# A hybrid diffusion block on one core: the inverted blocks are stored two weight tiles later, and the values are scaled on ScalarE instead of GpSimd

## The chip, the cores and the metric

The kernel runs on one core of a Trainium2 chip. The metric is device time in microseconds (us). The core has five engines with queues of their own: TensorE (PE in the rows; PEld is its weight load), VectorE (DVE), ScalarE (ACT), GpSimd (POOL) and SyncE (SP), which here only issues transfers. Each engine takes its instructions in the order in which they are written; between engines they wait for one another by semaphores.

## What is computed

One layer over 1024 latent tokens and 256 context tokens of width 1024: modulation, a token mixer, and a mixture of 16 experts. The change lies in the mixer, in its input projection and in what prepares the chunked DeltaNet scan behind it. Cut to that:

```
proj = einsum("btd,de->bte", h, w_in)
u = silu(conv(proj[..., :CONV_CH], conv_w, conv_b))        # depthwise 3x3 (latent), 1x3 (context)
q, k, v, xs, bs, cs = split(u)
k = k * rsqrt(sum(k * k) + EPS)                            # per head
...
# chunked: unit lower triangular solve of (I + lmat) against v * beta and k * beta * exp(G)
uw = triangular_solve(lmat + eye(CHUNK), rhs, lower=True, unit_diagonal=True)
```

The kernel doesn't normalise the keys themselves. Their norms go into the gates and into the values: each value row of a head is multiplied by a number from the key norm of that token and head (`irk`), before the scan.

## The kernel before

**Tiles of the projection.** `tiles` lists 28 tiles of 128 output columns, in this order: keys (tiles 0 to 3), B (4, 5), queries (6 to 9), C (10, 11), output gates (12 to 18), values (19 to 22), x (23 to 26), one last gate tile (27). `NM` is 28, `M_Z0` 12, `M_V0` 19, `DN_H` 4. Key, B, value and x tiles also have 256 context columns. The loops of all engines run over the tile number `m`:

- TensorE multiplies tile `m` (line 2007) and does small jobs between, among them transposes (lines 1965, 1969) of tiles whose SiLU is done.
- ScalarE first does the SiLU of tile `m - 1` (line 2189), then copies tile `m` from PSUM (lines 2083 and 2085; gates line 2099), then the results of the jobs (lines 2135, 2142).
- VectorE convolves the tile, a chain of nine accumulations (`conv`, lines 2363 to 2374). Four value tiles and the first x tile are also turned on VectorE (line 2373) instead of on TensorE; SP stores them to DRAM (`tokens_out`, line 1704) and loads them back with tokens on the partitions (`tokens_in`, line 1716, semaphore `v_in` for values).
- SP loads weight tile `m` into a ring of four buffers (line 1725); the load waits (`w_used`) until tile `m - 4` is used. In the same loop, so in the same queue, stand its other transfers.

**The blocks.** While the gate tiles are multiplied, VectorE inverts all 32x32 diagonal blocks of the triangular matrices at once (lines 2417 to 2450) and then raises `blk_dve` to 3. `batch_out` is SP's part: it waits for `blk_dve` and issues eight stores of the inverted blocks to `xy_dram` (lines 1695, 1696).

**The values.** When the convolution of tile 23 is done, GpSimd multiplies the four value tiles, 128x1280 each, by `irk` as soon as each has landed (line 785), and raises `zero` for each. Next in its queue it zeroes buffers of the scan (`AT`, `XY`, `W`: lines 788 to 794), and SP's first loads into them wait for `zero`. TensorE and VectorE wait for it before the scan too.

Of the kernel before, what the change touches and what calls it, by code (L numbers as in the profile page):

```python
# [5 lines left out]
P = 128  # L6
# [9 lines left out]
def hybrid_block(nc, x, c, ctx, c_ctx, ada_w, ada_b, norm_g, w_in, conv_w, conv_b, dn_A_log, dn_dt_bias,  # L16
# [47 lines left out]
    with ExitStack() as es:  # L64
# [359 lines left out]
        def pe_scan(pe):  # L424
# [34 lines left out]
            def block_vy(step):  # L459
                d, n = step  # L460
                if step == (1, 0):
                    pe.wait_ge(sem("zero"), 6 + DN_H)
                pe.wait_ge(sem("s_wq"), part(2, step, 1))
                in_region(d, (slice(0, P), slice(0, P)), W[d], Yd[d], W_R[d][0]).then_inc(sem("s_blk"), 1)

# [278 lines left out]
        def pool_scan(pool):  # L744
            p = nc.gpsimd

            def with_eg(step):
                d, n = step
                t = tile_of(step)
                pool.wait_ge(sem(f"ld_kg{d}"), 16 * n)  # L750
                if lat(step):
                    if nl(step) > 0:
                        pool.wait_ge(sem("s_op"), turn(d, nl(step)))
                    p.tensor_tensor(qgT[d], qT[:, :, cols(t)], kgT[d], ALU.mult).then_inc(sem("s_qg"), 1)
                    pool.wait_ge(sem("s_qg"), turn(d, nl(step) + 1))
                p.tensor_tensor(kgT[d], kT[:, :, cols(t)], kgT[d], ALU.mult).then_inc(sem("s_kg"), 1)

            def decayed_hs(step):
                d, n = step
                t = tile_of(step)  # L760
                if lat(step):
                    pool.wait_ge(sem("s_fs"), turn(d, nl(step) + 1))
                pool.wait_ge(sem("s_hs"), turn(d, n))
                p.tensor_tensor(hs[d], hs[d], bc(eGt[:, t, d, SM], SSM_P), ALU.mult).then_inc(sem("s_hg"), 1)

            def query_e(step):
                d, n = step
                pool.wait_ge(sem(f"ld_qk{d}"), 16 * (nl(step) + 1))
                pool.wait_ge(sem("s_ee"), turn(d, n + 1))
                p.tensor_tensor(QE[d], QE[d], e_of(step), ALU.mult).then_inc(sem("s_qe"), 1)  # L770

            def tail_x(step):
                d, n = step
                t = tile_of(step)
                if n > 0:
                    pool.wait_ge(sem("s_ts"), turn(d, n))
                p.tensor_tensor(xw[d], heads(xtok[:, t, :], SSM_H), bc(wtail[:, t, d, SM], SSM_P), ALU.mult)\
                    .then_inc(sem("s_xw"), 1)


            pool.wait_ge(sem("conv"), n_conv(M_V0 + DN_H + 1))
            for i in range(DN_H):
                pool.wait_ge(sem("v_in"), 16 * (i + 1))
                v_ = vtok[:, :, i * P:(i + 1) * P]
                p.tensor_tensor(v_, v_, bc(irk[:, :, i], P), ALU.mult).then_inc(sem("zero"), 1)
            pool.wait_ge(sem("w_used"), NM - 1)
            for d in range(2):
                p.memset(flat(AT[d]), 0.0).then_inc(sem("zero"), 1)
            pool.wait_ge(sem("w_used"), NM)
            p.memset(flat(XY[0]), 0.0).then_inc(sem("zero"), 1)  # L790
            pool.wait_ge(sem("conv"), n_conv(NM))
            p.memset(flat(XY[1]), 0.0).then_inc(sem("zero"), 1)
            pool.wait_ge(sem("w_used"), NM + 1)
            p.memset(W[1][:, :, 0:BL], 0.0).then_inc(sem("zero"), 1)
            pool.wait_ge(sem("aux_used"), N_AUX)
            pool.wait_ge(sem("xy_out"), 128)
            pool.wait_ge(sem("loaded"), 16 * 12)
            for s in range(-2, 2 * NS):
                own = steps[s] if s >= 0 else None
                nxt = steps[s + 1] if -1 <= s < 2 * NS - 1 else None  # L800
                two = steps[s + 2] if s + 2 < 2 * NS else None
                if lat(nxt):
                    query_e(nxt)
                if nxt and nxt[1] > 0:
                    with_eg(nxt)
                if own and 0 < own[1] < LAST:
                    decayed_hs(own)
                if nxt and nxt[1] < LAST:
                    tail_x(nxt)

        def sp_scan(sp_, last_in):
# [64 lines left out]
            load_e(steps[0])  # L876
            load_e(steps[1])
            last_in()
            sp_.wait_ge(sem("zero"), 3 + DN_H)
            load_at(steps[0])  # L880
            load_at(steps[1])
            sp_.wait_ge(sem("xy_out"), 128)
            sp_.wait_ge(sem("zero"), 4 + DN_H)
            load_xy(steps[0])
            sp_.wait_ge(sem("zero"), 5 + DN_H)
            load_xy(steps[1])
            sp_.wait_ge(sem("w_used"), NM + 1)
            sp_.wait_ge(sem("aux_used"), N_AUX)
# [768 lines left out]
        def _(sp_):  # L1657
# [62 lines left out]
            for m in range(NM):  # L1720
                s = (m + 1) % NW
                if m + 1 >= NW:
                    sp_.wait_ge(sem("w_used"), max(2, m + 1 - NW + 1))
                col = tiles[m][0]
                sp_.dma_start(wring[s], w_k[:, :, col:col + P]).then_inc(sem(f"w_in{s}"), 16)
                if m == 0:
                    gate_load()
                if m == NW - 2:
                    sp_.dma_start(rw[:], rw_k).then_inc(sem("taps_in"), 16)

                mj = m - 4
                for kind, i, part in (jobs[mj] if mj >= 0 else []):
                    if kind == "grow" and i == 0:
                        sp_.wait_ge(sem("aux_used"), AUX[(kind, i, part)] + 1)
                        for k, dst in enumerate((g_dram, eg_dram)):
                            for half in range(2):
                                sp_.dma_start(dst[half * 120:(half + 1) * 120], gst[:, (2 * k + half) * P:(2 * k + half + 1) * P])\
                                    .then_inc(sem("g_out"), 16)
                    elif kind == "grow":
                        sp_.wait_ge(sem("aux_used"), AUX[(kind, i, part)] + 1)  # L1740
                        sp_.dma_start(bd_dram.rearrange("w r p -> r w p"), bst.rearrange("r (w p) -> r w p", w=2))\
                            .then_inc(sem("g_out"), 16)
                    elif kind == "ktok" and part == len(XG) - 1:
                        sp_.wait_ge(sem("aux_used"), AUX[(kind, i, part)] + 1)
                        sp_.dma_start(kt_dram[:, :, cols(i)].rearrange("t p c -> p t c"), kst[i % 2])\
                            .then_inc(sem(f"turned_out{i % 2}"), 16)
                    elif kind == "kk":
                        sp_.wait_ge(sem("aux_used"), AUX[(kind, i, part)] + 1)
                        st = staged((kind, i, part))[0]
                        sp_.dma_start(kk_dram[i], stage[st]).then_inc(sem(f"stg_out{st}"), 16)  # L1750
                        for b in range(NB):
                            rows = slice(BL * b, BL * (b + 1))
                            sp_.dma_start(kb_dram[i, :, b].rearrange("h (j i) -> j h i", i=BL),
                                          heads(stage[st])[rows, :, rows]).then_inc(sem(f"stg_out{st}"), 16)
                if m == M_K3 + 11:
                    batch_loads()
                if m == M_Z0 + 7:
                    batch_out()
                if m - 5 in BY_DVE:
                    j = BY_DVE.index(m - 5)  # L1760
                    tokens_out(j)
                    if j > 0:
                        tokens_in(j - 1)
# [81 lines left out]
        def _(pe):  # L1845
# [172 lines left out]
            pe.wait_ge(sem("pfree"), NM)  # L2018
            pe.wait_ge(sem("aux_used"), N_AUX)
            pe.wait_ge(sem("loaded"), 16 * 12)  # L2020
            pe.wait_ge(sem("zero"), 1 + DN_H)
            pe_scan(pe)
            pe_tail(pe)

# [2 lines left out]
        def _(act):  # L2027
# [79 lines left out]
            def take_jobs(m):  # L2107
                for job in jobs[m]:
# [62 lines left out]
                    if kind == "kn" and i == 0:  # L2171
                        act.wait_ge(sem("aux_used"), aux + 1)
                        a(rk2, lnr, ACT.Exp, scale=-1.0)
                        a(irk, lnr, ACT.Exp, scale=0.5).then_inc(sem("lnb"), 1)

            for m in range(NM + 1):
                if m == NM - 1:
                    for step in steps[:2]:
                        decay(act, step)
                if m >= 1 and is_conv(m - 1):  # L2180
# [7 lines left out]
                    bcol = vcols[:, V_CB + col // P:V_CB + col // P + 1]  # L2188
                    ins = a(dst, cacc[n_conv(mm) % 2][:, 0:w], ACT.Silu, bias=bcol)  # L2189
                    if kind in ("k", "q"):  # L2190
                        ins.then_inc(sem("silu_kq"), 1)
                        act.wait_ge(sem("silu_kq"), n_kq(mm) + 1)
                        ins = a(ctmp[:, 0:w], dst, ACT.Square)
                    ins.then_inc(sem("silu"), 1)
                if m == 1:
# [9 lines left out]
                    take_jobs(m)  # L2205
                if m == 1:
                    gates_second()
                if m == M_Z0 + 1:
                    act.wait_ge(sem("blk_dve"), 1)
                    a(yo_f, yo_f, ACT.Exp).then_inc(sem("g_act"), 1)  # L2210
# [6 lines left out]
        def _(dve):  # L2217
# [240 lines left out]
                        mask_dn(dve, step)  # L2458
                conv(m)
            dve.wait_ge(sem("loaded"), 16 * 12)  # L2460
            dve.wait_ge(sem("zero"), 1 + DN_H)
            dve_scan(dve, link)
            dve_tail(dve, link)

# [18 lines left out]
```

## Time and profile before

| | us |
|---|---|
| median of 3 runs (lowest, highest) | 1360.34 (1360.0, 1365.95) |
| span of the profiled execution, first to last instruction | 1356.6 |
| TensorE matmul busy | 1233.9 (91%) |
| VectorE busy | 765.7 (56%) |
| ScalarE busy | 429.7 (32%) |
| GpSimd busy | 225.3 (17%) |

The profiled execution's own time isn't listed apart from its span; the median of the runs is 3.7 us above the span. The projection runs to about 550 us, the scan from there to about 752 us, then the output projection and the experts. Busy shares are averages over these stages; the change is in the last third of the projection.

### The profile page before, as it was taken

The page shows a single profiled execution, that of the slowest core. Times are in us where ns is not written, and L with a number is a line of the kernel's source. Part 1 is how long each engine was busy: PE and PEld are TensorE (multiplying, and loading weights), DVE is VectorE, ACT ScalarE, POOL GpSimd, SP SyncE. Part 2 cuts the span into 40 slices and gives each one's busy share as a digit, 9 for nine tenths or more (in the row PEclk, how much of TensorE's full clock was granted, in tenths as well). Part 3 has the DMA queues.
Part 4 walks back from the last instruction along what each step waited for, and adds up shares of the span by engine and source line. Part 5 has one row for each costly group of instructions (what it writes and reads, how often), then busy time and mean ns, then how long its engine had stood idle before and what let it go on. Part 6 is the DMA issues. An engine that isn't in the chain of part 4 may idle for free.

```text
span 1356.6 us, 14715 instructions
## 1 busy us (share of the span) xinstructions
PE 1233.9 (91%) x5488; PEld 717.2 (53%) x5488; DVE 765.7 (56%) x1113; ACT 429.7 (32%) x1109; POOL 225.3 (17%) x204
## 2 busy tenths in 40 slices
PE   5999999999989999899999779991599999999992
PEld 3555555455445555689999534441344444444441
DVE  5299889887925888389898457647500101010106
ACT  6333242313111112578877335531011010101113
POOL 0300000010000021266667000000101111010112
PEclk9999999999999999899999989995699999999996
DMA  9923444552142433466766735527389999999967
GB/s 364 282 78 111 130 151 139 147 164 85 45 145 58 88 80 82 106 197 208 231 221 193 279 139 187 186 78 287 116 309 330 338 334 339 338 329 343 323 223 198
DMA packets 206164, 270.69 MB, mean 200 GB/s; under 512 B 73685, under 2 KB 122830, under 8 KB 206094
## 3 DMA queue, kind: packets, MB, share of 16 engines
q1 hardware_dynamic: 186182, 212.54, 48.0%
q0 software_dynamic: 13840, 50.86, 12.2%
q10 hardware_dynamic: 6072, 6.35, 1.4%
q8 instruction: 44, 0.72, 0.2%
q14 instruction: 26, 0.21, 0.1%
HBM read 217.75 MB, written 51.97 MB: 199 GB/s over the span
## 4 chain that ended last, share of the span: by engine, by line
PE 78%; DVE 11%; DMA 5%; SPq 2%; ACT 2%; issue 1%; POOLq 0%; ACTq 0%; DVEq 0%
PE ps L2007 23%; PE ps L1193 16%; PE ps L1216 8%; PE ps L1150 8%; PE ps L448 5%; PE ps L429 4%; DMA arena<-ada_w 2%; DVE arena L2445 2%; DVE arena L2374 2%; DVE arena L2443 2%; DMA arena<-w_in 1%; PE ps L1906 1%; PE ps L522 1%; PE ps L495 1%; DMA scan_dram<-arena 1%
## 5 line engine op out<-in xcount | busy, mean ns | idle before, releaser
L2007 PE MATMUL ps<-arena 128*128 128x512 f32 (+1 forms) x1072 | 425.2, 555 | 5.1 <-DMA arena<-w_in 5.1
L2007 PEld LDWEIGHTS ps<-arena 128*128 128x128 f32 x1072 | 202.2, 191 | 205.5 <-issue 195.2
L1193 PE MATMUL ps<-arena 128*128 128x512 f32 x512 | 226.9, 597 | 1.4 <-ACT arena L1338 1.4
L2374 DVE SCALAR_TENSOR_TENSOR arena<-arena,taps 128x1024 f32<-128x1024 f32 x160 | 207.3, 1296 | 5.5
L1193 PEld LDWEIGHTS ps<-arena 128*128 128x128 f32 x512 | 96.7, 192 | 116.6 <-issue 114.8
L1525 DVE TENSOR_TENSOR arena<-arena,ps 128x512 f32<-128x512 f32 x16 | 11.0, 687 | 223.2 <-PE ps L1193 223.2
L1150 PE MATMUL ps<-arena 128*128 128x512 f32 x256 | 116.7, 604 | 1.3 <-DMA arena<-w_out 1.3
L1216 PE MATMUL ps<-arena 128*128 128x512 f32 x256 | 112.5, 593 | 0.0
L448 PE MATMUL ps<-arena 128*128 128x128 f32 (+5 forms) x632 | 72.6, 261 | 6.8 <-DVE arena L658 3.9
L1216 PEld LDWEIGHTS ps<-arena 128*128 128x128 f32 x256 | 47.6, 191 | 54.0 <-issue 54.0
L1150 PEld LDWEIGHTS ps<-arena 128*128 128x128 f32 x256 | 47.4, 193 | 52.3 <-issue 50.8
L448 PEld LDWEIGHTS ps<-arena 128*128 128x128 f32 (+4 forms) x632 | 65.2, 174 | 14.6 <-issue 7.8
L1356 ACT ACTIVATE arena<-ps 128x512 f32<-128x512 f32 x16 | 9.6, 597 | 198.8 <-PE ps L1193 198.8
L1604 POOL DMA_INDIRECT y_dram<-arena x14 | 22.3, 1592 | 289.5 <-DVE arena L1532 289.5
L2189 ACT ACTIVATE arena<-arena,vcols 128x1280 f32<-128x1280 f32 (+1 forms) x20 | 25.9, 1297 | 136.0 <-DVE arena L2374 135.9
L1338 ACT ACTIVATE arena<-ps 128x512 f32<-128x512 f32 x32 | 19.0, 595 | 143.6 <-PE ps L1182 143.6
L429 PE MATMUL ps<-arena 128*128 128x128 f32 x448 | 63.2, 285 | 0.2 <-DVE arena L669 0.2
L1531 DVE TENSOR_SCALAR arena<-ps,arena 128x512 f32<-128x512 f32 x14 | 10.5, 751 | 91.7 <-PE ps L1216 91.7
L2390 DVE SCALAR_TENSOR_TENSOR arena<-arena,silu_c 128x256 f32<-128x256 f32 x112 | 56.9, 508 | 4.0
L429 PEld LDWEIGHTS ps<-arena 128*128 128x128 f32 x448 | 56.3, 194 | 3.1 <-issue 1.1
L1812 POOL DMA_DIRECT2D arena<-ada_w x16 | 14.4, 902 | 259.4 <-DVE arena L2390 218.0
L633 DVE TENSOR_TENSOR arena<-arena,neg_mask 128x512 f32<-128x512 f32 (+1 forms) x36 | 46.5, 1294 | 1.1 <-DMA arena<-g_dram 1.1
(332 smaller groups left out, 1577.0 us busy)
## 6 DMA issues: line engine op xcount, KB each, us to landing
arena<-exp_w_gate SPq DMA_DIRECT2D x16, 2048.0 KB, 11.0
arena<-exp_w_up SPq DMA_DIRECT2D x16, 2048.0 KB, 9.7
arena<-exp_w_down SPq DMA_DIRECT2D x16, 2048.0 KB, 10.9
arena<-ada_w POOLq DMA_DIRECT2D x16, 1024.0 KB, 6.5
arena<-w_in SPq DMA_DIRECT2D x28, 512.0 KB, 4.9
arena<-ada_w SPq DMA_DIRECT2D x4, 2048.0 KB, 19.7
arena<-x SPq DMA_DIRECT2D x16, 512.0 KB, 6.4
arena<-g_dram SPq DMA_DIRECT2D x16, 512.0 KB, 5.6
```

The costliest lines, as they stand in the source:

```text
L429: last = mm(out[:, h * P:(h + 1) * P], lhsT[:, h, :], rhs[:, h, :], start=True, stop=True)
L448: last = mm(heads(bA[d][:])[rows, h, cc], lhsT[k, h, rows], rhs[k, h, cc], start=True, stop=True)
L633: return nc.vector.tensor_tensor(out, out, bh(neg_mask[:, d, :], n), ALU.add)
L1150: last = mm(ps[2 + 2 * s + h][:], mixT[s][:, k, :], wo[:, k, h * 512:(h + 1) * 512], start=(k == 0), stop=(k == KD - 1))
L1193: last = mm(ps[gu_bank[s] + j][:], xsT[s][:, k, :], ew[s][j][:, k, :], start=(k == 0), stop=(k == KD - 1))
L1216: last = mm(ps[down_bank(e) + h][:], hidT[s][:, k, :], ew[s][2][:, k, h * 512:(h + 1) * 512], start=(k == 0), stop=(k == KF - 1))
L2007: last = mm(ps[3 * (m % 2) + gi][:, 0:w], wring[(m + 1) % NW][:, k, :], hT[:, k, o:o + w], start=(k == 0), stop=(k == KD - 1))
L2189: ins = a(dst, cacc[n_conv(mm) % 2][:, 0:w], ACT.Silu, bias=bcol)
L2374: ins = v.scalar_tensor_tensor(accg, cin_l[ci % 2][:, j // 3:j // 3 + GR, j % 3:j % 3 + GW], tp[:, j:j + 1], accg, ALU.mult, ALU.add)
L2390: ins = v.scalar_tensor_tensor(out, blk[:, k, :], silu_c[:, k, 0:1], out, ALU.mult, ALU.add)
L2443: link(v.tensor_tensor(tm, yo4[:, :, j, j + 1:BL].unsqueeze(3).to_broadcast([P, 3, n, j]), z4[:, :, j, 0:j].unsqueeze(2).to_broadcast([P, ...
L2445: link(v.tensor_tensor(z4[:, :, j + 1:BL, 0:j], z4[:, :, j + 1:BL, 0:j], tm, ALU.subtract))
```

## The change

Four things are changed. `batch_out` moves in SP's loop from tile 19 to tile 21. GpSimd's four products are gone; ScalarE does them in their place as 40 copies of 128x128 (ten for each value tile) with a column of `irk` as scale, three value tiles at the end of its turn for tile 24 and the fourth at the end of that for tile 25. The waits for `zero` are lowered by four where the four products counted, and what waited for the products waits for a new semaphore, `v_sc`. The semaphore of the SiLU of keys and queries is merged with one that an earlier stage used.

```diff
@@ pool_scan
-            pool.wait_ge(sem("conv"), n_conv(M_V0 + DN_H + 1))
-            for i in range(DN_H):
-                pool.wait_ge(sem("v_in"), 16 * (i + 1))
-                v_ = vtok[:, :, i * P:(i + 1) * P]
-                p.tensor_tensor(v_, v_, bc(irk[:, :, i], P), ALU.mult).then_inc(sem("zero"), 1)
             pool.wait_ge(sem("w_used"), NM - 1)
             for d in range(2):
                 p.memset(flat(AT[d]), 0.0).then_inc(sem("zero"), 1)
@@ sp_scan
-            sp_.wait_ge(sem("zero"), 3 + DN_H)
+            sp_.wait_ge(sem("zero"), 3)
             load_at(steps[0])
             load_at(steps[1])
             sp_.wait_ge(sem("xy_out"), 128)
-            sp_.wait_ge(sem("zero"), 4 + DN_H)
+            sp_.wait_ge(sem("zero"), 4)
             load_xy(steps[0])
-            sp_.wait_ge(sem("zero"), 5 + DN_H)
+            sp_.wait_ge(sem("zero"), 5)
             load_xy(steps[1])
@@ SP's loop over the tiles
-                if m == M_Z0 + 7:
+                if m == M_Z0 + 9:
                     batch_out()
@@ TensorE and VectorE before the scan (block_vy's wait for zero in the same way)
-            pe.wait_ge(sem("zero"), 1 + DN_H)
+            pe.wait_ge(sem("v_sc"), DN_H)
@@ ScalarE
+            def values_scaled(i):
+                act.wait_ge(sem("v_in"), 16 * (i + 1))
+                for t in range(NT):
+                    v_ = vtok[:, t, i * P:(i + 1) * P]
+                    last = a(v_, v_, ACT.Copy, scale=irk[:, t, i:i + 1])
+                last.then_inc(sem("v_sc"), 1)
...
-                        ins.then_inc(sem("silu_kq"), 1)
-                        act.wait_ge(sem("silu_kq"), n_kq(mm) + 1)
+                        ins.then_inc(sem("rms"), 1)
+                        act.wait_ge(sem("rms"), 2 * NT + n_kq(mm) + 1)
...
+                if m == M_V0 + DN_H + 1:
+                    for i in range(DN_H - 1):
+                        values_scaled(i)
+                if m == M_V0 + DN_H + 2:
+                    values_scaled(DN_H - 1)
```

On SP, in the last third of the projection, before the change (`w_in` is a weight tile, `xy_dram` the inverted blocks, `tok_dram` the turned values; the first row ends with the load of tile 19):

```order
L1725 DMA arena<-w_in 128x8x128 [waits w_used] x5
L1695 DMA xy_dram<-arena 8x16x1024 [waits blk_dve]
L1696 DMA xy_dram<-arena 2x16x1024
...
L1725 DMA arena<-w_in 128x8x128 [waits w_used] x5
L1704 DMA tok_dram<-arena 32x40x32 [waits tok_turned]
```

The same place after the change, where its lines are numbered five lower:

```order
L1720 DMA arena<-w_in 128x8x128 [waits w_used] x7
L1690 DMA xy_dram<-arena 8x16x1024 [waits blk_dve]
L1691 DMA xy_dram<-arena 2x16x1024
...
L1720 DMA arena<-w_in 128x8x128 [waits w_used] x3
L1699 DMA tok_dram<-arena 32x40x32 [waits tok_turned]
```

The loads of tiles 20 and 21 have moved from behind the eight stores to ahead of them; that of tile 22 is now the first behind.

On ScalarE, from the copies of tile 24 (the first two rows) to the SiLU of tile 25 (the last), before:

```order
L2083 ACTIVATE arena<-ps 128x256 [waits conv,w_used]
L2085 ACTIVATE arena<-ps 128x8x64 x2
L2189 ACTIVATE arena<-arena,vcols 128x1280 [waits conv]
L2083 ACTIVATE arena<-ps 128x256 [waits conv,w_used]
L2085 ACTIVATE arena<-ps 128x8x64 x2
L2135 ACTIVATE arena<-ps 128x4x128 [waits aux] x2
L2135 ACTIVATE arena<-ps 128x2x128 [waits aux]
L2189 ACTIVATE arena<-arena,vcols 128x1280 [waits conv]
```

The same stretch after the change (L2175 are the products, of which the three value tiles in a row read alike and one is shown; L2191 is the SiLU):

```order
L2078 ACTIVATE arena<-ps 128x256 [waits conv,w_used]
L2080 ACTIVATE arena<-ps 128x8x64 x2
L2175 ACTIVATE arena<-arena,gates 128x128 [waits v_in]
L2175 ACTIVATE arena<-arena,gates 128x128 x9
...
L2191 ACTIVATE arena<-arena,vcols 128x1280 [waits conv]
L2078 ACTIVATE arena<-ps 128x256 [waits conv,w_used]
L2080 ACTIVATE arena<-ps 128x8x64 x2
L2130 ACTIVATE arena<-ps 128x4x128 [waits aux] x2
L2130 ACTIVATE arena<-ps 128x2x128 [waits aux]
L2175 ACTIVATE arena<-arena,gates 128x128 [waits v_in]
L2175 ACTIVATE arena<-arena,gates 128x128 x9
L2191 ACTIVATE arena<-arena,vcols 128x1280 [waits conv]
```

Thirty products, with three waits for a landed value tile, now stand ahead of the SiLU of tile 24, and ten with one such wait ahead of that of tile 25.

## Rows read from the trace of the kernel before

**Rows 1.** The page's head.

```profile
span 1356.6 us, 14715 instructions
```

**Rows 2.** Waits of TensorE, 300 to 560 us: total, times, longest.

```profile
PE ps L2007 <- DMA arena<-w_in: 5.1, 1, 5.1
PE ps L1965 <- ACT arena L2189: 2.9, 2, 2.6
```

**Rows 3.** Timeline of SP, 300 to 560 us: start, duration, engine, line.

```profile
301.25 34.98 SPq L1725 DMA_DIRECT2D arena<-w_in  x3
376.29 0.67 SPq L1695 DMA_DIRECT2D xy_dram<-arena  x1
...
385.19 40.58 SPq L1725 DMA_DIRECT2D arena<-w_in  x5
```

**Rows 4.** Timeline of TensorE, 300 to 570 us.

```profile
352.98 13.90 PE L2007 MATMUL ps<-arena 128*128 128x512 f32 x32
...
399.39 1.04 PE L1969 MATMUL ps<-ident,arena 128*128 128x128 f32 x8
405.55 105.75 PE L2007 MATMUL ps<-arena 128*128 128x512 f32 x288 [5.12 <-DMA arena<-w_in]
513.89 1.06 PE L1965 MATMUL ps<-ident,arena 128*128 128x128 f32 x8 [2.59 <-ACT arena L2189]
```

**Rows 5.** Two windows: length, busy time by engine, PEclk, DMA share, GB/s.

```profile
405.55:410.00 4.45, 4.45 (x6) 1.87 (x7) 4.34 (x4) 0.00 (x0) 0.00 (x0) 0.50 1.00 287
547.00:560.00 13.00, 9.01 (x59) 7.80 (x59) 1.57 (x3) 6.12 (x14) 2.25 (x3) 0.76 0.46 120
```

**Rows 6.** Timeline of ScalarE, 300 to 570 us.

```profile
399.59 0.39 ACT L2083 ACTIVATE arena<-ps 128x256 f32<-128x256 f32 x1 [15.72 <-PE ps L2007]
...
425.40 0.38 ACT L2083 ACTIVATE arena<-ps 128x256 f32<-128x256 f32 x1 [10.74 <-PE ps L2007]
...
494.15 0.38 ACT L2083 ACTIVATE arena<-ps 128x256 f32<-128x256 f32 x1 [1.03 <-PE ps L2007]
494.43 1.08 ACT L2085 ACTIVATE arena<-ps 128x512 f32<-128x512 f32 x2
512.38 1.36 ACT L2189 ACTIVATE arena<-arena,vcols 128x1280 f32<-128x1280 f32 x1 [16.87 <-DVE arena L2374]
...
522.08 0.38 ACT L2135 ACTIVATE arena<-ps 128x256 f32<-128x256 f32 x1 [6.12 <-PE ps L1965]
```

**Rows 7.** Timeline of VectorE, 360 to 570 us.

```profile
477.57 0.35 DVE L2363 TENSOR_SCALAR arena<-arena,taps 128x256 f32<-128x256 f32 x1 [3.14 <-DMA tok_dram<-arena]
...
486.51 5.21 DVE L2374 SCALAR_TENSOR_TENSOR arena<-arena,taps 128x1024 f32<-128x1024 f32 x4
494.67 1.93 DVE L2363 TENSOR_SCALAR arena<-arena,taps 128x256 f32<-128x256 f32 x1 [2.95 <-ACT arena L2083]
...
515.56 0.35 DVE L2363 TENSOR_SCALAR arena<-arena,taps 128x256 f32<-128x256 f32 x1 [3.21 <-DMA tok_dram<-arena]
...
517.78 12.49 DVE L2374 SCALAR_TENSOR_TENSOR arena<-arena,taps 128x1024 f32<-128x1024 f32 x8
...
532.89 0.63 DVE L2363 TENSOR_SCALAR arena<-arena,taps 128x256 f32<-128x256 f32 x1 [1.41 <-ACT arena L2083]
```

**Rows 8.** Timeline of GpSimd, 250 to 570 us.

```profile
491.80 4.64 POOL L785 TENSOR_TENSOR arena<-arena,gates 128x1280 f32<-128x1280 f32 x2 [192.94 <-DVE arena L2374]
497.48 2.36 POOL L785 TENSOR_TENSOR arena<-arena,gates 128x1280 f32<-128x1280 f32 x1 [1.03 <-DMA arena<-tok_dram]
518.53 2.73 POOL L785 TENSOR_TENSOR arena<-arena,gates 128x1280 f32<-128x1280 f32 x1 [18.69 <-DMA arena<-tok_dram]
521.21 0.98 POOL L788 MEMSET arena<- 128x512 f32 x2
532.42 0.95 POOL L790 MEMSET arena<- 128x1024 f32 x1 [10.23 <-PE ps L2007]
```

**Rows 9.** ScalarE's groups by line and shape: busy us, mean ns of one, idle before.

```profile
L595 ACT ACTIVATE arena<-arena,wtail 128x128 f32<-128x128 f32 x72 | 22.8, 391 | 0.5 <-DMA arena<-kt_dram 0.5
```

More of the change, by code:

```diff
@@ L461, in block_vy @@
                 if step == (1, 0):
-                    pe.wait_ge(sem("zero"), 6 + DN_H)
+                    pe.wait_ge(sem("zero"), 6)
                 pe.wait_ge(sem("s_wq"), part(2, step, 1))
@@ L2460, in _ @@
             dve.wait_ge(sem("loaded"), 16 * 12)
-            dve.wait_ge(sem("zero"), 1 + DN_H)
+            dve.wait_ge(sem("v_sc"), DN_H)
             dve_scan(dve, link)
```

## The prediction

> **What bounds the kernel now.** I read the page's span first, then the waits of TensorE in the last third of the projection (300 to 560 us, from the output gates' tiles to the start of the scan), because both edits lie there. The span is 1356.6 us [rows 1]; the median of the three runs shown, 1360.34 us, is 3.7 us more, so I work in the span's time and take the difference off the median. TensorE waits little in this stretch: one wait of 5.1 us for a weight load, and two of 2.9 us in all for ScalarE's SiLU, the longer 2.6 us [rows 2]. Everything turns on these two, and on what stands behind them.
>
> *The weight wait.* SP issues three weight tiles (the last is tile 19) by 336.23 us, then nothing until 376.29 us, when VectorE has finished the block inversion; it issues the eight stores of the inverted blocks, and the next weight load goes out only at 385.19 us [rows 3]. The reader should see one load kept behind a wait that has nothing to do with it. TensorE finishes tile 19 and its eight transposes at 400.43 us and starts tile 20 at 405.55 us, idle 5.12 us until that load has landed [rows 4]: 405.5 - 385.2 = 20.3 us after its issue, behind the stores. The idle time has a tail: from 405.55 to 410.00 us the granted clock is 0.50, which is 1.2 of 2.4 GHz [rows 5].
>
> ScalarE's copies of the context columns out of PSUM, one for each tile, are a ruler for this. Tiles 20 and 24 are copied at 425.40 and 494.15 us, so a full-speed tile takes (494.15 - 425.40)/4 = 17.19 us. Tile 19 is copied at 399.59 us [rows 6]; tile 20 should follow after 17.19 us and some 0.9 us of transposes (1.04 us, slightly overlapped), at 417.7 us. It comes at 425.40 us: 7.7 us late, made of 5.1 us idle and 2.5 us of slow clock.
>
> *The SiLU wait.* From tile 20 to tile 25 TensorE runs without a gap, to 511.30 us; then it waits 2.59 us for the SiLU of tile 24 before it may transpose that tile [rows 4]. SiLU waits for VectorE's convolution of tile 24. The convolution of tile 23 runs from 477.57 us to 486.51 + 5.21 = 491.72 us, 14.15 us. That of tile 24, which has the same instructions, starts at 494.67 us [rows 7] and has ended when its SiLU starts at 512.38 us [rows 6], 17.7 us: its first instruction takes 1.93 us instead of 0.35 us. GpSimd's products are in that place: two from 491.80 us over 4.64 us, a third from 497.48 us. The fourth, at 518.53 us, lies in the convolution of tile 25 [rows 8], whose eight long accumulations take 12.49 us, where four take 5.21 us [rows 7]: 12.49 - 10.42 = 2.1 us more.
>
> **The change, part by part.**
>
> *Stores two tiles later.* Loads 20 and 21 now precede the stores in SP's order. Load 20 needs only that tile 16 has been used. Tile 17 starts at 352.98 us [rows 4], so load 20 goes out at about 352.3 us, load 21 one z tile later, about 367 us, both before the inversion is done at 376.29 us [rows 3]. Tile 20 starts at 400.3 us; load 20 has 48 us for what took 20.3 us at its worst. The stores are neither earlier nor later: SP reaches their wait at 367 instead of 336 us, and it ends at 376.29 us either way. Gain: 5.1 + 2.5 = 7.7 us. The bounds are 5.1 (the clock falls anyway) and 7.7; I take 7.7, since without the gap nothing in the rows sets the clock back.
>
> What is late next is load 22, now directly behind the stores. If it takes the same 20.3 us, it lands at 405.5 us; tile 22 starts at 400.3 + 2 x 17.19 = 434.7 us. 29 us cover it. The Trainium skill (DMA: Bandwidth & Descriptors, section Queues, rings and completion order) says that each engine that issues such DMAs owns one row of rings and that descriptors of a ring are consumed in order; by that alone the delay is handed to load 22, and the first gain is gone: 2.6 us would be left of the sum. The 20.3 us agree with the rule; the 29 us decide against what it would do here, and it stands below as a rival.
>
> *No products on GpSimd.* Four instructions of some 2.35 us go. With them goes what VectorE loses: 17.7 - 14.15 = 3.5 us in tile 24, 2.1 us in tile 25. In the time of before, the convolution of tile 24 would end at 508.8 us and its SiLU (1.4 us) at 510.2 us, ahead of TensorE's 511.30 us. So the whole wait of 2.59 us goes, with 1.1 us to spare; the rest of the 3.5 us buys nothing. The convolution of tile 25 waits for its copy and for the stores of a turned tile [rows 7]; the turn is 3.5 us earlier, and so it starts at 515.56 - 3.5 = 512.0 us. In before it ends at 517.78 + 12.49 = 530.27 us, 14.7 us long; without the 2.1 us it ends at 524.6 us. Two masks of 1.2 us in all follow (530.27 us to 532.89 us less 1.41 us of waiting). TensorE ends tile 26 at 529.6 instead of 532.2 us, and the convolution of tile 26, which in before starts at 532.89 us after that wait for ScalarE's copy, starts at 530.3 us; VectorE is free from 525.8 us. From there the chain runs as before into the scan, so 2.6 us arrive there.
>
> GpSimd's zeroing of AT moves from 521.21 us [rows 8] to the end of tile 25, and with it SP's six loads into AT, which stand before nothing that is due before 530 us. These two memsets now lie beside the start of tile 25's convolution. One such meeting is in the rows: the memset at 532 us, where the first instruction took 0.63 instead of 0.35 us [rows 7]. Price 0.3 us of VectorE, at most the 0.98 us of both memsets, hidden by its 4.5 us of idle time before tile 26.
>
> *Forty products on ScalarE.* The nearest row is the same form, 128x128 with a column as scale: 391 ns each, 22.8 us over 72, 0.317 us apiece in groups of four [rows 9]. I take 0.317 us: 9.5 us for thirty, 3.2 us for ten. Upper bound unoverlapped: 11.7 and 3.9 us. They stand in ScalarE's queue behind the copies of tile 24, which end at 495.51 us [rows 6]. The third value tile has landed by 497.48 us, when GpSimd could start on it [rows 8], and ScalarE needs it only at 501.9 us. So the thirty end at 505.0 us (507.2 at most); behind them stands the SiLU of tile 24, which cannot start before 508.8 us. Cover 3.8 us (1.6). The last ten follow the third copy of tile 25, which ended at 522.46 us [rows 6] and now ends 2.6 us earlier, at 519.9 us. The fourth value tile landed at 518.53 us [rows 8] and comes 3.5 us earlier, since the turn ahead of it in SP's queue does. They end at 523.1 us; the next SiLU is due at 524.6 us, and TensorE needs it at 529.6 us. Price nothing; without cover 3.2 us. A function table should not be loaded: SiLU and copies alternate in that timeline with none between. The renamed semaphores wait for the same events.
>
> **Sum.** 7.7 + 2.6 = 10.3 us off: 1356.6 to 1346.3 us of span, and 1360.34 - 10.3 = 1350.0 us. One unknown remains: the clock at the scan's start. From 547 to 560 us it is 0.76 [rows 5], so about 6.2 of 13 us run at half speed, costing at most 3.1 us. That could vanish or double when everything arrives earlier: plus or minus 3.1 us; I take 0.
>
> **Rivals.**
>
> 1. *ScalarE gives the second gain back.* If the thirty products cost over 0.48 us each, or the third tile is scaled late, SiLU passes 511.3 us and TensorE waits again. All of the 2.6 us lost: 1352.6 us. Against: 1.6 us of room even at 391 ns each.
>
> 2. *The weight wait only moves.* Load 22, or a wait for the stores, stops TensorE for as long as load 20 did, or the loads do not go out early after all. Only 2.6 us remain: 1357.7 us. For: one queue, 20.3 us. Against: 29 us of room.
>
> 3. *Slower: ScalarE waits for a value tile inside its queue.* GpSimd could wait for the fourth tile without stopping anyone; ScalarE holds the SiLU of tile 25 and the copies of tile 26 behind that wait, and TensorE's transposes and VectorE's last convolution wait for these. Ten products and the SiLU need 4.6 us, so a landing after 525.0 us (in the time of before) costs TensorE one for one, and after 535.3 us the kernel is slower than before. GpSimd's wait for it was 18.69 us [rows 8]. A landing 20 us later than in the rows, at 538.5 us, gives 13.5 - 10.3 = 3.2 us more: 1363.5 us. Against: in the rows it landed 6.5 us before that point, behind a turn that is now 3.5 us earlier.
>
> **How the numbers follow.** Forecast 0.66, rival 1 0.13, rival 2 0.10, rival 3 0.05, and 0.06 for things not foreseen, on both sides. The predicted time is the forecast's, 1350.0 us. Its own range is 1346.9 to 1353.1 us. The range runs from 1346.6 to 1356.0 us: it takes in rival 1 or a clock that is not given back (both 1352.6 us), each with a slow stretch 3.1 us longer, and 0.3 us beyond, the distance of the lowest run shown from the median; it leaves out rivals 2 and 3. About 0.5%, or 6.8 us, can be told from no change by such measurements; that puts the bound at 1353.5 us. Faster 0.77 (forecast, most of rival 1), same 0.18 (rival 2, the edges), slower 0.05.
>
> **What would show it.** Right: no wait of TensorE for weights near 400 us, clock 1.00 after it, the copies of tiles 19 and 20 some 18.1 us apart; the convolution of tile 24 at 14.2 us; the transposes at the end of tile 25 without a wait; the thirty products over before the SiLU. Wrong: a weight load that TensorE waits for at tile 22, an idle ScalarE ahead of a product with SiLU due, or a longer low clock at the scan's start.

## The result and the profile after

The changed kernel takes 1348.89 us (median of 4 runs, 1346.8 to 1350.37) against 1360.28 us (4 runs): a ratio of 0.9911, with a 95% interval of 0.9888 to 0.9934. Measured again in another set of runs it was 1348.39 against 1360.32 us, 0.9900 (0.9881 to 0.9919). The profiled execution has a span of 1348.0 us, 8.6 us less than before.

TensorE's waits from 300 to 560 us after the change (total, times, longest), to be read against [rows 2]:

```profile
PE ps L448 <- ACT arena L601: 2.4, 2, 1.9
PE ps L448 <- DVE arena L658: 1.6, 2, 0.8
PE ps L1960 <- ACT arena L2130: 0.6, 1, 0.6
PE ps L1960 <- ACT arena L2191: 0.3, 1, 0.3
```

The 5.1 us for a weight load are gone, and of the 2.9 us for the SiLU (now line 2191) 0.3 us are left, at the last transposes. The others belong to those transposes (line 2130) and to the scan's start (line 448), and were there before. SP's timeline shows the first edit, to be read against [rows 3]:

```profile
303.12 66.02 SPq L1720 DMA_DIRECT2D arena<-w_in  x5
378.12 0.67 SPq L1690 DMA_DIRECT2D xy_dram<-arena  x1
...
387.02 32.86 SPq L1720 DMA_DIRECT2D arena<-w_in  x3
```

Five loads instead of three are out before the stores, the last at 369.1 us; the stores start when the inversion ends, as before. TensorE's timeline, against [rows 4]:

```profile
401.25 1.04 PE L1964 MATMUL ps<-ident,arena 128*128 128x128 f32 x8
402.13 103.29 PE L2002 MATMUL ps<-arena 128*128 128x512 f32 x288
505.25 1.04 PE L1960 MATMUL ps<-ident,arena 128*128 128x128 f32 x8
506.12 7.03 PE L2002 MATMUL ps<-arena 128*128 128x512 f32 x16
```

Tile 20 follows the transposes at once, and the granted clock from 402 to 410 us is 1.00. The same 288 matmuls take 103.29 instead of 105.75 us: those 2.46 us are the half clock that stood behind the gap. At 505.25 us the transposes of tile 24 follow without a wait. ScalarE's timeline, against [rows 6]:

```profile
401.45 0.39 ACT L2078 ACTIVATE arena<-ps 128x256 f32<-128x256 f32 x1 [15.72 <-PE ps L2002]
...
419.52 0.39 ACT L2078 ACTIVATE arena<-ps 128x256 f32<-128x256 f32 x1 [2.98 <-PE ps L2002]
...
489.50 8.87 ACT L2175 ACTIVATE arena<-arena,gates 128x128 f32<-128x128 f32 x30
503.37 1.36 ACT L2191 ACTIVATE arena<-arena,vcols 128x1280 f32<-128x1280 f32 x1 [5.00 <-DVE arena L2381]
...
513.69 3.02 ACT L2175 ACTIVATE arena<-arena,gates 128x128 f32<-128x128 f32 x10
519.04 1.36 ACT L2191 ACTIVATE arena<-arena,vcols 128x1280 f32<-128x1280 f32 x1 [2.32 <-DVE arena L2381]
523.73 0.38 ACT L2078 ACTIVATE arena<-ps 128x256 f32<-128x256 f32 x1 [3.33 <-PE ps L2002]
```

The copies of tiles 19 and 20 are 18.07 us apart (25.81 before). The thirty products take 8.87 us and are followed by 5.00 us of waiting for VectorE, the ten by 2.32 us: both fit ahead of their SiLU. VectorE's timeline, against [rows 7]:

```profile
489.20 0.35 DVE L2370 TENSOR_SCALAR arena<-arena,taps 128x256 f32<-128x256 f32 x1 [3.14 <-DMA tok_dram<-arena]
...
498.13 5.21 DVE L2381 SCALAR_TENSOR_TENSOR arena<-arena,taps 128x1024 f32<-128x1024 f32 x4
506.07 0.53 DVE L2370 TENSOR_SCALAR arena<-arena,taps 128x256 f32<-128x256 f32 x1 [2.73 <-DMA tok_dram<-arena]
...
508.47 10.53 DVE L2381 SCALAR_TENSOR_TENSOR arena<-arena,taps 128x1024 f32<-128x1024 f32 x8
...
524.22 0.63 DVE L2370 TENSOR_SCALAR arena<-arena,taps 128x256 f32<-128x256 f32 x1 [4.02 <-ACT arena L2078]
```

The convolution of tile 24 now takes 498.13 + 5.21 - 489.20 = 14.14 us, and the eight accumulations of tile 25 take 10.53 instead of 12.49 us. Beside the memsets that moved there (505.48 to 506.46 us on GpSimd), tile 25's first instruction takes 0.53 instead of 0.35 us, and 4.02 us of idle time before tile 26 hide it.

From tile 19's copy to tile 26's, which VectorE's last convolution waits for, it is 523.73 - 401.45 = 122.28 us; before it was 532.40 - 399.59 = 132.81 us (the chain of before has that copy at 532.40 us). That is 10.5 us less, where the sum had 10.3 us. The span lost only 8.6 us because everything before tile 19 came 1.86 us later in this execution. Most of it arises in the kernel's head: a group of TensorE's matmuls that starts 0.2 us later at 40.72 us is followed by one that starts 1.87 us later at 49.22 us. The windows from 40 to 48 us, before and after (length, TensorE busy, PEclk, DMA share, GB/s):

```profile
40.00:48.00 8.00, 8.00 (x53) 1.00 0.92 168
```

```profile
40.00:48.00 8.00, 8.00 (x43) 0.79 0.86 153
```

The code there is the same. The profiled executions of the runs below have it one way or the other: tile 19's copy lies at 399.4 to 399.8 us in one group, at 401.2 to 401.5 us in the other. Four variants of the changed kernel (`e5_no_products`, `e6_quarters`, `e8_four_at_once`, `e9_hold`) are in the early group, so it is part of the spread of the runs and no work of the change.

### The profile page after: what moved, and what is told of

Its sections match the earlier page's. It is cut to its first block, busy times and chain, and to the rows that moved or that the text cites. A ratio compares the mean times of both kernels' runs of the same rounds, so it can differ in the third digit from the quotient of the medians.

```text
span 1348.0 us, 14750 instructions
## 1 busy us (share of the span) xinstructions
PE 1232.0 (91%) x5488; PEld 714.8 (53%) x5488; DVE 762.8 (57%) x1113; ACT 441.5 (33%) x1149; POOL 214.2 (16%) x200
## 4 chain that ended last, share of the span: by engine, by line
PE 87%; DVE 5%; DMA 3%; ACT 2%; SPq 1%; issue 1%; POOLq 0%; ACTq 0%; DVEq 0%
PE ps L2002 30%; PE ps L1188 16%; PE ps L1211 8%; PE ps L1145 8%; PE ps L448 5%; PE ps L429 4%; DMA arena<-ada_w 1%; PE ps L522 1%; PE ps L1901 1%; PE ps L495 1%; DMA scan_dram<-arena 1%; PE ps L532 1%; PE ps L1177 1%; PE ps L496 1%; PE ps L511 1%
## 5 line engine op out<-in xcount | busy, mean ns | idle before, releaser
L2191 ACT ACTIVATE arena<-arena,vcols 128x1280 f32<-128x1280 f32 (+1 forms) x20 | 25.9, 1297 | 119.9 <-DVE arena L2381 119.7
L1526 DVE TENSOR_SCALAR arena<-ps,arena 128x512 f32<-128x512 f32 x14 | 10.5, 751 | 91.7 <-PE ps L1211 91.7
## 6 DMA issues: line engine op xcount, KB each, us to landing
arena<-exp_w_down SPq DMA_DIRECT2D x16, 2048.0 KB, 10.3
```

## The experiments

**The stores alone** (`e1_stores`), the kernel before with one number changed:

```diff
-                if m == M_Z0 + 7:
+                if m == M_Z0 + 9:
                     batch_out()
```

> The kernel before with the stores of the inverted blocks moved two tiles later, and nothing else. Theory: the two parts add up, and this one is worth the 5.1 us that TensorE waited for load 20 and the 2.5 us of half clock behind it: 1360.3 - 7.7 = 1352.6 us, no wait for a weight load, and the 2.6 us wait for the SiLU of tile 24 still there. Rival: the gain of the change came from the products alone and the stall only moves to load 22: about 1360 us, with a wait for weights near 435 us.

1353.16 us (6 runs) against 1361.29 us (23 runs): 0.9944 (0.9922 to 0.9966). No wait for a weight load is left; the copies of tiles 19 and 20 are 18.06 us apart. The 2.7 us wait for the SiLU stays, and it has got a tail. TensorE's timeline of before, behind the transposes of [rows 4], and that of this run:

```profile
514.79 7.03 PE L2007 MATMUL ps<-arena 128*128 128x512 f32 x16
```

```profile
402.03 103.29 PE L2007 MATMUL ps<-arena 128*128 128x512 f32 x288
507.99 1.94 PE L1965 MATMUL ps<-ident,arena 128*128 128x128 f32 x8 [2.68 <-ACT arena L2189]
509.73 7.69 PE L2007 MATMUL ps<-arena 128*128 128x512 f32 x16
```

The transposes behind the wait take 1.94 instead of 1.06 us and the next sixteen matmuls 7.69 instead of 7.03 us: the granted clock is 0.83 from 507.99 to 517.20 us, where it was 1.00 in before from 513.89 to 521.60 us. The theory holds, the rival (the gain is the products' alone) is out. But these 1.5 us come off the gain: from tile 19's copy to tile 26's it is 126.63 us, 6.2 us less than before and not 7.7.

**The products alone** (`e2_values`), the changed kernel with the stores put back:

```diff
-                if m == M_Z0 + 9:
+                if m == M_Z0 + 7:
                     batch_out()
```

> The changed kernel with the stores put back two tiles earlier, so only the products are moved to ScalarE. Theory: 2.6 us, 1357.7 us; the convolution of tile 24 takes 14.2 instead of 17.7 us, TensorE transposes without a wait after tile 25, and the 5.1 us wait for load 20 and the half clock behind it are as before. Rival: the products' move is worth nothing alone (1360.3 us), since the convolution was not what the SiLU waited for.

1356.44 us (12 runs) against 1361.29 us: 0.9968 (0.9954 to 0.9981), or 4.4 us (2.6 to 6.3). TensorE's timeline has the first wait and not the second:

```profile
405.92 105.70 PE L2002 MATMUL ps<-arena 128*128 128x512 f32 x288 [5.25 <-DMA arena<-w_in]
511.46 1.04 PE L1960 MATMUL ps<-ident,arena 128*128 128x128 f32 x8
```

The interval's lower end is the forecast for this part. From tile 19's copy to tile 26's it is 529.94 - 399.83 = 130.11 us, 2.7 us less than before. What the 4.4 us have beyond that is not shown in any place: the spans of the two profiled executions differ by only 1.9 us, the scan being 0.8 us shorter here (its clock was not low, see below) and what follows it 1.3 us longer. Together the parts give 0.56% + 0.32% = 0.88%, the change 0.89%: by their times they add up, within wide intervals. In the traces 6.2 + 2.7 = 8.9 us, and the change 10.5 us: the 1.5 us of low clock behind the SiLU's wait in `e1_stores` are saved only when the products go too.

**TensorE kept busy through the wait** (`e3_fill`), the kernel before:

```diff
                 if 1 <= m < NM:
+                    if m == M_V0 + 1:
+                        pe.wait_ge(sem("pfree"), m - 1)
+                        hold(ps[0], 11)
                     arrived(pe, m)
```

> The kernel before, in which TensorE multiplies constants into a free bank (11 matmuls of 256 columns, some 5 us) while it would wait for load 20, so the load is as late as before but TensorE does not idle. Theory: the 7.7 us are 5.1 us of waiting and 2.5 us of clock; with the clock kept at 1.00 the second part alone comes back: 1357.8 us, tiles 19 and 20 copied 23.3 us apart (before 25.8, after 18.1). Rival: the slow first matmuls of tile 20 come from the transfers that run beside them, not from the idle time: 1360.3 us, 25.8 us apart.

1360.56 us (12 runs) against 1361.29 us: 0.9994 (0.9979 to 1.0009). No difference is shown, and the interval just takes in the forecast 1357.8 us too, so the time decides nothing. But the place that it was made for went by the theory. TensorE's timeline (each of these matmuls of constants shows as two records):

```profile
400.34 4.91 PE L414 MATMUL ps<-cum_mask,ident 128*128 128x256 f32 x22
405.62 103.39 PE L2010 MATMUL ps<-arena 128*128 128x512 f32 x288 [0.36 <-DMA arena<-w_in]
511.98 1.55 PE L1965 MATMUL ps<-ident,arena 128*128 128x128 f32 x8 [2.97 <-ACT arena L2192]
513.32 8.28 PE L2010 MATMUL ps<-arena 128*128 128x512 f32 x16
```

The load came as late as ever, beside the same stores, yet the 288 matmuls took 103.39 us, and tiles 19 and 20 were copied 23.44 us apart. From 405.60 to 410.00 us the granted clock was 1.00 with the transfers at a DMA share of 1.02, where in before it was 0.50 at 1.00 [rows 5]. So it was the idle time that set the clock down, not the transfers. Of these 2.4 us 2.1 us were given back at the next wait: 0.4 us more of waiting for the SiLU, then a low clock behind it (1.55 and 8.28 us for what takes 1.06 and 7.03 us), and from tile 19's copy to tile 26's it is 132.50 us, 0.3 us less than before. My 1357.8 us left out that a gap further on could lose the clock too.

**One weight tile later** (`e4_one_tile`), the changed kernel:

```diff
-                if m == M_Z0 + 9:
+                if m == M_Z0 + 8:
                     batch_out()
```

> The changed kernel with the stores one weight tile later instead of two, so load 21 stands right behind them. Theory: a load behind the stores lands some 20 us after its issue, at about 406 us, and tile 21 starts only near 418 us; no wait, the same time as the changed kernel, 1348.9 us. Rival (the delay goes to the next load): TensorE waits for load 21, and up to 7.7 us are lost again, 1356.6 us.

1348.46 us (4 runs) against 1361.29 us: 0.9898 (0.9873 to 0.9923), the same as the change, with no wait of TensorE for weights. SP's timeline and TensorE's:

```profile
387.01 32.87 SPq L1720 DMA_DIRECT2D arena<-w_in  x4
```

```profile
402.12 103.29 PE L2002 MATMUL ps<-arena 128*128 128x512 f32 x288
```

Load 21 now went out at 387.0 us, behind the stores, and nobody needed it yet: if it takes the 20.3 us of load 20 in before, it lands 12 us ahead of tile 21 (an estimate). Two tiles are one more than it takes.

**No products** (`e5_no_products`): the changed kernel with its waits, but the values stay unscaled.

```diff
-                for t in range(NT):
-                    v_ = vtok[:, t, i * P:(i + 1) * P]
-                    last = a(v_, v_, ACT.Copy, scale=irk[:, t, i:i + 1])
-                last.then_inc(sem("v_sc"), 1)
+                act.sem_inc(sem("v_sc"), 1)
```

> The changed kernel without the forty products (the values are left unscaled, and their waits for landed tiles stay). Theory: the products cost nothing, hidden in ScalarE's idle time: 1348.9 us, within 0.2%. Rival: they cost up to the 11.9 us that ScalarE spends on them, or contend with VectorE: faster by over 3 us.

1349.98 us (4 runs) against 1360.57 us (19 runs): 0.9923 (0.9892 to 0.9954). Leaving out 11.9 us of ScalarE's work gains nothing that the times show, and in the trace the copies of tiles 19 and 26, at 399.36 and 521.64 us, are 122.28 us apart as in the changed kernel: the products are hidden.

**Products in quarters** (`e6_quarters`), the changed kernel:

```diff
-                    v_ = vtok[:, t, i * P:(i + 1) * P]
-                    last = a(v_, v_, ACT.Copy, scale=irk[:, t, i:i + 1])
+                    for c in range(i * P, (i + 1) * P, BL):
+                        v_ = vtok[:, t, c:c + BL]
+                        last = a(v_, v_, ACT.Copy, scale=irk[:, t, i:i + 1])
```

> The changed kernel with each product cut into four of 128x32, so 120 instructions stand ahead of the SiLU of tile 24 and 40 ahead of that of tile 25; the same elements. The fixed part of an instruction makes them some 0.225 us each (0.297 us for 128x128, 0.25 us for 128x64): 27 us instead of 8.9 us. Theory of the cover: the SiLU of tile 24 then starts at 516.5 instead of 503.4 us, TensorE waits for it from 505.3 to 518 us, and the kernel loses 12.7 us: 1361.6 us, slower than before. Rival: TensorE has other slack there, and the loss is below 4 us.

1363.21 us (10 runs) against 1360.57 us: 1.0012 (0.9996 to 1.0028), so against the changed kernel's 1348.89 us some 14 us were lost. The products in ScalarE's timeline, then what TensorE's shows behind them:

```profile
487.74 25.53 ACT L2176 ACTIVATE arena<-arena,gates 128x32 f32<-128x32 f32 x120
513.16 1.36 ACT L2192 ACTIVATE arena<-arena,vcols 128x1280 f32<-128x1280 f32 x1
```

```profile
514.67 1.94 PE L1960 MATMUL ps<-ident,arena 128*128 128x128 f32 x8 [11.01 <-ACT arena L2192]
516.40 8.77 PE L2002 MATMUL ps<-arena 128*128 128x512 f32 x16
```

Each instruction costs 25.53/120 = 0.213 us, a little less than assumed. The SiLU follows the last of them directly, and TensorE waits 11.0 us and then runs on a low clock (0.9 + 1.7 us more). So the cover is there, and it ends at 25.5 - 11.0 = 14.5 us of products, where the first rival put it (30 times 0.48 us).

**Products on GpSimd, one tile later** (`e7_pool_later`), on top of `e1_stores`:

```diff
-            pool.wait_ge(sem("conv"), n_conv(M_V0 + DN_H + 1))
+            pool.wait_ge(sem("conv"), n_conv(M_V0 + DN_H + 2))
```

> Stores two tiles later, products still on GpSimd, but begun one tile later, after the convolution of tile 24. Theory: GpSimd's products stop VectorE wherever they meet it; now they meet only the convolution of tile 25, which has about 5 us to spare before tile 26's copy. The convolution of tile 24 takes 14.2 us and TensorE does not wait for its SiLU; that of tile 25 grows by 4 to 8 us. Time 1348.9 us if it fits, up to 1352 us if it doesn't. Rival: what slowed tile 24 was not GpSimd: its convolution stays at 17.7 us, 1352.6 us, as with the stores alone.

1350.08 us (4 runs) against 1360.57 us: 0.9915 (0.9883 to 0.9948). GpSimd's timeline, VectorE's and TensorE's:

```profile
502.72 9.48 POOL L785 TENSOR_TENSOR arena<-arena,gates 128x1280 f32<-128x1280 f32 x4 [202.34 <-DVE arena L2374]
```

```profile
488.50 0.35 DVE L2363 TENSOR_SCALAR arena<-arena,taps 128x256 f32<-128x256 f32 x1 [2.69 <-DMA tok_dram<-arena]
...
497.43 5.21 DVE L2374 SCALAR_TENSOR_TENSOR arena<-arena,taps 128x1024 f32<-128x1024 f32 x4
505.80 1.72 DVE L2363 TENSOR_SCALAR arena<-arena,taps 128x256 f32<-128x256 f32 x1 [3.16 <-DMA tok_dram<-arena]
...
512.52 1.16 DVE L2368 TENSOR_SCALAR arena<-arena,taps 128x1024 f32<-128x1024 f32 x1
```

```profile
525.79 1.94 PE L1965 MATMUL ps<-ident,arena 128*128 128x128 f32 x8 [2.37 <-ACT arena L2189]
527.52 7.72 PE L2007 MATMUL ps<-arena 128*128 128x512 f32 x16
...
548.35 1.13 PE L448 MATMUL ps<-arena 128*128 128x128 f32 x8 [1.92 <-ACT arena L601]
```

GpSimd's products stop VectorE wherever they meet it: tile 24's convolution is back at 14.1 us, and between its first instruction at 505.80 us and the fourth at 512.52 us tile 25's loses 5.1 us (1.6 us apart in the changed kernel). TensorE waits 2.4 us for that one's SiLU instead. The Trainium skill (SBUF — State Buffer, section Who interferes with whom) calls the pair of ports that VectorE and GpSimd share an exclusive lock: where a VectorE instruction uses that pair too, the engine that issues first has it for its whole instruction, and the other waits. The 1.72 us for an instruction of 0.35 us beside GpSimd's products of 2.4 us agree.

So the rival is out: it was GpSimd's products that slowed tile 24. But the 5 us to spare at tile 25 were not there. By its time this run can't be told from the change, nor, as the intervals overlap, from `e1_stores`. By the traces the loss has only moved one tile on: from tile 19's copy to the first block product of the scan (line 448) it is 548.35 - 401.17 = 147.18 us here, 147.45 us in `e1_stores`, and 143.10 us in the changed kernel. The span is no longer than the changed kernel's, since this execution was 1.9 us shorter in the scan and 2.0 us behind it, places that the edit does not touch. What was gained on ScalarE is that the products stop no convolution there; that GpSimd one tile later would do as well is not shown.

**All four value tiles at once** (`e8_four_at_once`), the changed kernel:

```diff
                 if m == M_V0 + DN_H + 1:
-                    for i in range(DN_H - 1):
+                    for i in range(DN_H):
                         values_scaled(i)
-                if m == M_V0 + DN_H + 2:
-                    values_scaled(DN_H - 1)
```

> The changed kernel with all four value tiles scaled at the end of ScalarE's turn for tile 24, so that ScalarE waits inside its queue for the fourth tile, whose load stands behind the turn in the convolution of tile 24. Theory of the third rival's mechanism: ScalarE stands until the landing at about 508.5 us, scales for 3 us, and the SiLU of tile 24 ends at 513 instead of 504.7 us; TensorE waits 7.7 us: 1356.6 us. Rival: the wait is hidden: 1348.9 us.

1360.01 us (10 runs) against 1360.57 us: 0.9992 (0.9973 to 1.0011): the whole gain is gone. ScalarE's timeline and TensorE's:

```profile
507.78 3.03 ACT L2175 ACTIVATE arena<-arena,gates 128x128 f32<-128x128 f32 x10 [11.31 <-DMA arena<-tok_dram]
510.71 1.34 ACT L2191 ACTIVATE arena<-arena,vcols 128x1280 f32<-128x1280 f32 x1
```

```profile
512.20 1.94 PE L1960 MATMUL ps<-ident,arena 128*128 128x128 f32 x8 [8.69 <-ACT arena L2191]
513.93 8.30 PE L2002 MATMUL ps<-arena 128*128 128x512 f32 x16
```

ScalarE stands 11.3 us for the fourth tile with a SiLU behind it that was due, TensorE waits 8.7 us, and its clock falls: with 0.9 us in the transposes and 1.3 us in the matmuls behind them it is 10.9 us. The forecast 1356.6 us had the wait, at 7.7 us, and not the clock. This is the third rival, made to happen: the split into three and one is a part of the change that matters as much as the engine.

**The idle places at the scan's start filled** (`e9_hold`), the changed kernel with six more matmuls of constants, and **the changed kernel again** (`e10_again`) in the same runs:

```diff
                     block_vy(nxt)
+                if s < 0:
+                    hold(bB[1], 1)
...
                     block_vp(nxt)
+                if s < 0:
+                    hold(bB[1], 1)
...
+            hold(ps[2], 4)
             pe.wait_ge(sem("pfree"), NM)
             pe.wait_ge(sem("aux_used"), N_AUX)
```

> The changed kernel with six matmuls of constants (256 columns each) into free banks in TensorE's idle places at the start of the scan: four while it waits for the last evacuation of the projection, two behind the first block products. Theory, on the clock that the prediction left open: the half clock of some 10 us there comes from these idle places, and its price is up to 3 us; with the fill the first block products take 1.1 instead of 1.7 us, and the time is 1346 to 1348 us, below the changed kernel of the same call. Rival: the chain there is made of waits for ScalarE and VectorE, and the clock is worth nothing: the same as the changed kernel.

> The changed kernel once more, on the chip and in the rounds of the filled one, as what that is to be compared with, and as a second measurement of the change: 0.991 to 0.992 of the kernel before.

1346.52 us (4 runs, 1345.01 to 1347.62) filled, 1348.39 us (1346.04 to 1350.75) not, against 1360.32 us (7 runs): 0.9891 (0.9873 to 0.9910) and 0.9900 (0.9881 to 0.9919). The intervals overlap, so by the times it isn't settled that the filled one is faster. TensorE's timeline, filled:

```profile
540.54 1.89 PE L414 MATMUL ps<-cum_mask,ident 128*128 128x256 f32 x8
542.63 1.13 PE L448 MATMUL ps<-arena 128*128 128x128 f32 x8 [0.20 <-ACT arena L605]
...
545.90 1.53 PE L448 MATMUL ps<-arena 96*64 96x64 f32 x16
...
744.52 1.03 PE L414 MATMUL ps<-cum_mask,ident 128*128 128x256 f32 x4
```

and not filled:

```profile
544.24 1.70 PE L448 MATMUL ps<-arena 128*128 128x128 f32 x8 [1.92 <-ACT arena L601]
...
548.73 2.64 PE L448 MATMUL ps<-arena 96*64 96x64 f32 x16 [0.47 <-ACT arena L601]
...
748.59 1.03 PE L414 MATMUL ps<-cum_mask,ident 128*128 128x256 f32 x4
```

With the fill the same block products take 1.13 instead of 1.70 and 1.53 instead of 2.64 us; from 547 to 560 us the clock is 1.00 instead of 0.70. From the first block product to TensorE's first matmul behind the scan it is 744.52 - 542.63 = 201.9 us filled, 748.59 - 544.24 = 204.4 us not. So the low clock there is worth some 2 us. Executions of unfilled kernels also keep the full clock there at times: `e1_stores` shows 1.13 us for those first products, and 202.3 us for the same stretch. Over all twelve profiled executions the stretch is 201.9 to 202.5 us in the three with a clock of 1.00 from 547 to 560 us, and 202.8 to 205.7 us in the others.

## Why the prediction was right

The predicted 1350.0 us was met by 1348.89 us, and both terms of the sum are seen in their places: by the copies, tile 20 follows tile 19 sooner by 7.7 us, and tile 26 follows tile 20 sooner by 2.8 us (104.21 instead of 107.00 us). The median fell by 11.4 us (9.0 to 15.2 us by the interval). That this is so near the sum is in part chance: the head, the scan's start and the clock behind short waits move by 1 to 2 us each from execution to execution. The 3.7 us between median and span were part of that spread too: in every run whose time and span are both on record the time is 1.8 us above the span, so the profiled execution of before was some 2 us faster than the median (an estimate).

- *7.7 us from the stores.* Tiles 19 and 20 are 25.81 - 18.07 = 7.7 us closer. Alone it measured 0.56%, which is 7.6 us (4.6 to 10.6); that this is 7.7 us again is luck, since in that run's trace only 6.2 us of it reach tile 26. The split into 5.1 us of waiting and 2.5 us of clock is right: the matmuls got 2.46 us shorter, and filling the wait without shortening it gave the same 2.4 us (`e3_fill`).
- *2.6 us from the products.* The convolution went from 17.7 to 14.1 us and TensorE's 2.59 us went. The SiLU of tile 24 now ends at 503.37 + 1.36 = 504.73 us, 0.7 us ahead of tile 25's last matmul (402.13 + 103.29 = 505.42 us), where 1.1 us had been worked out. What I didn't see: this wait could also cost clock. It did not in the profile of before, but in `e1_stores` 1.5 us (0.88 us in the transposes, 0.66 us in the matmuls), in `e3_fill` 1.7 us. So the products' part is 2.6 us where the clock stays up and about 4 us where it falls; which of the two is the usual case, one profile of each kernel can't show. The range left room for it.
- *Products at no cost.* 0.296 us for each, not 0.317, and hidden (`e5_no_products`); the cover of 3.8 us was 5.0 us. The upper price and the place at which it would show were right (`e6_quarters`).
- *Rivals.* That the weight wait only moves: the place behind the stores did pass to load 22, and TensorE did not wait for it (29 us of room by the forecast); even load 21 has enough room (`e4_one_tile`). The slower side, ScalarE waiting for a value tile in its queue, needs the fourth tile's products earlier in that queue than the change puts them (`e8_four_at_once`).
- *The open clock.* At the scan's start it stayed low in the profile after, as assumed, and is worth some 2 us (`e9_hold`); the 3.1 us were a bound. The head of the kernel, which made tile 19 come 1.86 us later in the profile after, was not in the working at all.

## What to carry to other kernels

A queue that both prefetches and waits should be read for the loads behind each wait: here SP stood 40 us at the wait ahead of eight stores, and two weight tiles stood behind them. When elementwise work is moved between engines, ask what its old place collided with and what stands behind its new one; the same products one tile later on GpSimd moved TensorE's wait to the next tile, and on ScalarE the last ten of them one turn too early cost the whole gain. A wait of TensorE is worth more than its length when the clock falls in it, and closing one such wait can hand the loss to the next.

## What was not expected of the hardware

Waits of TensorE of nearly the same length had different consequences. Behind 2.59 us in before the granted clock was 1.00; behind 2.68, 2.97 and 2.37 us in `e1_stores`, `e3_fill` and `e7_pool_later` it was 0.83, 0.82 and 0.83 over the next 9 us, and sixteen matmuls took 7.69, 8.28 and 7.72 us instead of 7.03 us. In the head, 40 to 48 us, it was 1.00 or 0.79 in the same code. What decides between the two was not tried, and stays open; it makes 1 to 2 us at each such place, and could (an estimate) make up most of the 3.6 us by which the runs of the changed kernel differ.
